# Banded attention: 128 queries of one head in a unit, scores over 64 rows of the array

## The chip, the cores and the metric

The kernel runs on one core of a Trainium2 chip. The metric is the device time of one execution in microseconds (us), as the median of several runs. All arithmetic is float32 or float32r.

## The reference, cut to what matters

The program is a two-layer encoder over 2048 sample tokens and 256 prompt tokens of width 1024. Layer 0 has two kinds of local attention side by side, neighbourhood attention over a grid (8 heads) and banded attention (8 query heads, 2 key heads); layer 1 is a latent attention over all tokens. The change touches the banded attention alone. For each block of 128 queries, each head sees the 384 keys of the block before, the block itself and the block behind:

```
s = einsum('bnqhgd,bnkhd->bnhgqk', qb, kb)          # head dimension d = 64
s = where(valid & (abs(rel) <= 128), s + t5_bias, NEG)
p = softmax(concat([s, sink]))[..., :-1]
o = einsum('bnhgqk,bnkhd->bnqhgd', p, vb)
```

Four query heads share one key head. At the two ends of each sequence a block has only two key blocks. The result is multiplied by a SiLU gate and goes, with the neighbourhood heads, into one output projection.

## The kernel before

The stages run one after the other: start (norm, modulation, transposes), projection of layer 0, local attention (`local_stage`, L674), output of layer 0, latents, gate and heads of layer 1, MLA, output of layer 1. Between stages the engines meet.

`local_stage` works through eight head pairs. Pairs 0 to 3 are neighbourhood attention, pairs 4 to 7 the banded (window) one. `local_units` (L123) lists the units in the order in which all engines take them: for each pair nine bands of 256 tokens, four units (slots) a band, so 36 units a pair and 288 in all. A unit of any kind ends as a matrix of 128 partitions by up to 384 keys:

- `score` on TensorE (L826 to L847) writes it to one of four PSUM banks (`SB`). A unit of the window part is 64 queries of both heads of the pair. The query tile `q` holds, for every 64 tokens, 128 columns: head 0 in rows 0 to 63 of the first 64 columns, head 1 in rows 64 to 127 of the other 64, zeros elsewhere (memsets L804 and L952). One product over 128 rows against `kT`, in which the shared key head stands twice, then gives both heads at once.
- `bias` on VectorE (L902) adds a table of mask and bias and takes the negated peak; ScalarE takes the exponential (L897); VectorE normalises (L930).
- `transpose` on TensorE (L849) turns each block of 128 keys, ScalarE copies the result (L891), `weigh` on TensorE (L859) multiplies with the values into `out_ps`, and `mix` on VectorE (L932) picks the rows of each head, multiplies with the gate and writes `mixed`.

On TensorE the order is written out in L873 to L879: the score of unit i, the transposes of unit i - 4 (`TL`), the weighing of unit i - 5. A float32 product is two instructions (records) in the trace.

The tables of a window pair are made by GpSimd (L813 to L822), `full` and `head`, once for each half `e` of the 128 queries of a tile: partition 0 to 63 is head 0, 64 to 127 head 1. Loads are issued by SyncE (`load`, L746): the next pair but one is loaded when the pair two before is stored (L783 to L790). Semaphore targets of the loads are `QK`, `BIAS` and `VG` (L726 to L728). The queries of the window heads lie in DRAM as `wb_q`, one row for each head dimension, heads in pairs.

Of the kernel before, what the change touches and what calls it, by code (L numbers as in the profile page):

```python
# [22 lines left out]
ALU = mybir.AluOpType  # L23
# [3 lines left out]
P = 128  # L27
# [10 lines left out]
NEG = -1e30  # L38
# [34 lines left out]
def shape_constants():  # L73
    c = np.arange(GRID_W)
    start = np.clip(c - WIN_W // 2, 0, GRID_W - WIN_W)
    col_ok = (c[None, :] >= start[:, None]) & (c[None, :] < start[:, None] + WIN_W)

    edge = np.full((2, 4, QC, 3, OFFSETS, KC), -NEG)
    for i, cb in enumerate((0, 1, 3)):
        ok = col_ok[cb * QC:(cb + 1) * QC, KEY_COL[cb]:KEY_COL[cb] + KC]  # L80
        edge[:, :, :, i] = np.where(ok, 0.0, -NEG)[None, None, :, None, :]
    inner = edge.copy()
    for r in range(4):
        for i, o in enumerate(range(-4, 8)):
            if not -4 <= o - r <= 3:
                inner[:, r, :, :, i] = -NEG
    rel = np.arange(384)[None, :] - 128 - np.arange(P)[:, None]
    wb = np.where(np.abs(rel) <= 128, 0.0, -NEG).reshape(2, HD, 3 * P)
    onehot = (t5_bucket(np.arange(RELS) - 255)[None, :] == np.arange(32)[:, None])
    inv = (1.0 / (10000.0 ** (np.arange(0, ROPE, 2, dtype=np.float32) / ROPE))).astype(np.float32)  # L90
    pos = np.concatenate([np.arange(SEQ_S), np.arange(SEQ_P)]).astype(np.float32)
    ang = (inv[:, None] * pos[None, :]).astype(np.float32)
    cos = np.concatenate([np.cos(ang)] * 2).astype(np.float32)
    sin = np.concatenate([-np.sin(ang), np.sin(ang)]).astype(np.float32)
    heads4 = lambda t: np.tile(t, (4, 1)) * np.float32(MLA_SCALE)
    wave = np.stack([np.concatenate([heads4(np.cos(ang))] * 2), np.concatenate([heads4(np.sin(ang)), heads4(-np.sin(ang))])], 1)
    return {
        "ident": np.eye(P),
        "zero_rows": np.zeros((P, 960)),
        "mask_edge": edge.reshape(P, -1),  # L100
        "mask_inner": inner.reshape(P, -1),
        "mask_window": np.concatenate([wb.transpose(1, 0, 2)] * 2),
        "onehot": onehot,
        "rope_k": np.concatenate([cos, sin]),
        "rope_q": wave,
    }
# [567 lines left out]
def local_stage(nc, a, m):  # L674
# [20 lines left out]
    with ExitStack() as ctx:  # L695
# [11 lines left out]
        tables = [[sb(f"table{k}{i}", [P, 3 * W]) for i in range(PB)] for k in range(2)]  # L707
        edge, inner = [[x[:, 0:9 * P].rearrange("p (i o c) -> p i o c", i=3, o=OFFSETS) for x in t] for t in tables]
        full, head = [[x[:, 0:2 * W].rearrange("p (h c) -> p h c", h=2) for x in t] for t in tables]
        mask_window = sb("mask_window", [P, 2, 3 * P])  # L710
        zero = sb("zero", [P, 1])
        raw_w = [x[:, 0:2].rearrange("p h o c -> p h (o c)") for x in raw]
        sink = [sb(f"sink{i}", [P, 1]) for i in range(PB)]
        biased, probs, probsT = sb("biased", [P, 3, W]), sb("probs", [P, TL + 1, W]), sb("probsT", [P, 2, 3 * P])
        negpeak, total, rtotal = sb("negpeak", [P, U]), sb("total", [P, U]), sb("rtotal", [P, U])
        score_ps = [ps(f"score{i}", [P, CH]) for i in range(SB)]
# [7 lines left out]
        probsT_done, pv_done, mixed_done = sem("probsT"), sem("pv"), sem("mixed")  # L724
        block = ctx.enter_context(nc.Block())
        VG = lambda pair: 16 * (17 if pair < 4 else 3)  # L726
        QK = lambda pair: 16 * (3 if pair < 4 else 4)
        BIAS = lambda pair: 16 * (24 if pair < 4 else 7 if pair == 4 else 6)  # L728
        so_far = lambda size, pair: sum(size(p) for p in range(pair % PB, pair + 1, PB))
        MASKS = 16 * 2  # L730
        SPLIT = 3 * BAND
# [12 lines left out]
        @block.sync  # L744
        def _(sp):
            def load(pair):  # L746
                pp, kv = pair % PB, (pair - 4) // 2
                if pair >= PB:
                    sp.wait_ge(mixed_done, mixed_to[groups_of[pair - PB][-1]])
                src = m.na_q[pair] if pair < 4 else m.wb_q[pair - 4]  # L750
                for lo, hi, done in ((0, SPLIT, m.ahead_in), (SPLIT, TOK, qk_in[0])) if pair == 0 else ((0, TOK, qk_in[pp]),):
                    for h in range(2):
                        rows = slice(h * HD, (h + 1) * HD)
                        sp.dma_start(q[pp][rows, lo // HD:hi // HD, h], src[rows, lo:hi].rearrange("p (u x) -> p u x", x=HD))\
                          .then_inc(done, 16)
                    if pair < 4:
                        sp.dma_start(kT[pp][:, lo:hi], m.na_k[pair, :, lo:hi]).then_inc(done, 16)
                if pair < 4:
                    if pair:
                        load_raw(sp, a, m, raw[pp], pair, bias_in[pp])  # L760
                else:
                    for h in range(2):
                        rows = slice(h * HD, (h + 1) * HD)
                        sp.dma_start(kT[pp][rows], m.wb_k[kv]).then_inc(qk_in[pp], 16)
                        for e in range(2):
                            off = (((pair - 4) * 2 + h) * P + e * HD) * WB_PITCH + WB_LEFT
                            sp.dma_start(raw_w[pp][rows, e], dram_ap(m.wb_skew, off, [[WB_PITCH, HD], [1, 3 * P]]))\
                              .then_inc(bias_in[pp], 16)
                        sp.dma_start(sink[pp][rows], dram_ap(a["wb_sink"], (pair - 4) * 2 + h, [[0, HD], [1, 1]]))\
                          .then_inc(bias_in[pp], 16)  # L770
                if pair == 4:
                    sp.dma_start(mask_window[:], a["mask_window"]).then_inc(bias_in[pp], 16)
                if 0 < pair < 4:
                    load_values(sp, pair)
                if pair >= 4:
                    for h in range(2):
                        sp.dma_start(v_w[pp][:, :, h * HD:(h + 1) * HD], m.wb_v[kv]).then_inc(vg_in[pp], 16)
                    sp.dma_start(gT[pp][:], m.wb_g[pair - 4]).then_inc(vg_in[pp], 16)

            for pair in range(PB):  # L780
                load(pair)
            for pair in range(PAIRS):
                groups_ = sorted(set(groups_of[pair]))  # L783
                cuts = [0, NB] if pair < PAIRS - 1 else [0, NB - 2, NB]
                for lo, hi in zip(cuts, cuts[1:]):
                    sp.wait_ge(mixed_done, mixed_to[groups_[hi - 1]])
                    sp.dma_start(m.mixT[pair, :, lo * BAND:hi * BAND], mixed[pair % PB][:, lo * BAND:hi * BAND])\
                      .then_inc(stored[pair % PB], 16)
                if pair + PB < PAIRS:
                    load(pair + PB)  # L790
            for pp in range(PB):
                sp.wait_ge(stored[pp], so_far(STORES, PAIRS - PB + pp))

        @block.gpsimd
        def _(pool):
# [3 lines left out]
            for pair in range(PAIRS):  # L799
# [7 lines left out]
                if pair < 4:  # L807
                    for table, mask in ((edge, mask_edge), (inner, mask_inner)):
                        if made:
                            pool.wait_ge(table_done, made)  # L810
                        nc.gpsimd.tensor_tensor(table[pp], mask[:], raw[pp][:], ALU.subtract).then_inc(table_done, 1)
                        made += 1
                else:  # L813
                    for e in range(2):
                        for table, c in ((full, 0), (head, P)):
                            pool.wait_ge(table_done, made)
                            nc.gpsimd.tensor_tensor(table[pp][:, e, KEY0:W - c], mask_window[:, e, c:3 * P], raw_w[pp][:, e, c:3 * P],
                                                    ALU.subtract).then_inc(table_done, 1)
                            pool.wait_ge(table_done, made + 1)
                            nc.gpsimd.tensor_tensor(table[pp][:, e, KEY0 - 1:KEY0], zero[:], sink[pp][:], ALU.subtract)\  # L820
                              .then_inc(table_done, 1)
                            made += 2  # L822

        @block.tensor
        def _(pe):
            def score(i):  # L826
# [11 lines left out]
                else:  # L838
                    pe.wait_ge(biased_done, i - SB + 1)
                dst = score_ps[i % SB][:, KEY0:KEY0 + n]  # L840
                lhsT = q[pp][:, 4 * u.at + u.slot].rearrange("p h x -> p (h x)")
                if u.window:
                    rhs = kT[pp][:, u.k0 * P:u.k0 * P + n]
                else:
                    rhs = kT[pp][:, u.k0 * BAND:(u.k0 + u.nk) * BAND].rearrange("p (r c) -> p r c", c=GRID_W)\
                        [:, :, KEY_COL[u.slot]:KEY_COL[u.slot] + KC]
                nc.tensor.matmul(dst, lhsT, rhs, start=True, stop=True).then_inc(scores_done, 1)  # L847
# [53 lines left out]
        def _(dve):  # L901
# [30 lines left out]
            def mix(i):  # L932
# [7 lines left out]
                for h in range(2):  # L940
                    rows, cols = slice(h * HD, (h + 1) * HD), slice(u.at * BAND, (u.at + 1) * BAND)
                    if u.window:
                        view = lambda x: x[rows, cols].rearrange("p (s x) -> p s x", s=4)
                        picked = src[rows, :].rearrange("p (s h x) -> p s h x", s=4, h=2)[:, :, h]
                    else:
                        view = lambda x: x[rows, cols].rearrange("p (r b c) -> p r b c", r=4, b=4)
                        picked = src[rows, :].rearrange("p (b h r c) -> p b h r c", b=4, h=2, r=4)[:, :, h]\
# [1357 lines left out]
```

## Time and profile before

| what | value |
|---|---|
| median of 3 runs | 3965.17 us (3965.05 to 3972.85) |
| span of the profiled execution | 3962.1 us |
| instructions | 48762 |
| busy share of the span: TensorE, its weight loads, VectorE, ScalarE, GpSimd | 95%, 75%, 61%, 50%, 20% |
| window part (pairs 4 to 7) | about 1043 to 1256 us of the span |

In the trace PE is TensorE's matmuls, PEld its weight loads, DVE VectorE, ACT ScalarE, POOL GpSimd and SPq the DMA queue of SyncE. A row of the order of time has its start, its length, engine, line, operation, output and inputs by the program's names, rows*columns of the weights, the shape of what is streamed, and a count where several are merged; in brackets stands idle time before it and what ended that. Starts are recorded, ends of matmuls are modelled, so the distance from one start to the next is the firmer number. "Granted clock" (PEclk) is the share of full speed at which TensorE may run.

### The profile page before, as it was taken

The page shows a single profiled execution, that of the slowest core. Times are in us where ns is not written, and L with a number is a line of the kernel's source. Part 1 is how long each engine was busy: PE and PEld are TensorE (multiplying, and loading weights), DVE is VectorE, ACT ScalarE, POOL GpSimd, SP SyncE. Part 2 cuts the span into 40 slices and gives each one's busy share as a digit, 9 for nine tenths or more (in the row PEclk, how much of TensorE's full clock was granted, in tenths as well). Part 3 has the DMA queues.
Part 4 walks back from the last instruction along what each step waited for, and adds up shares of the span by engine and source line. Part 5 has one row for each costly group of instructions (what it writes and reads, how often), then busy time and mean ns, then how long its engine had stood idle before and what let it go on. Part 6 is the DMA issues. An engine that isn't in the chain of part 4 may idle for free. (4 is left out here: it accounts for less than half of the span.)

```text
span 3962.1 us, 48762 instructions
## 1 busy us (share of the span) xinstructions
PE 3772.7 (95%) x17892; PEld 2986.1 (75%) x17892; DVE 2409.9 (61%) x4328; ACT 1999.5 (50%) x3279; POOL 788.3 (20%) x379
## 2 busy tenths in 40 slices
PE   6999999979998998899789999999999999999899
PEld 3788888868886885788567777777777777777687
DVE  4444443358776555644677777777777777776344
ACT  4333333346765213332246666666666666666621
POOL 0000000011000000000323433444344344434400
PEclk7999999989999998999889999999999999999999
DMA  5453321267662431233521111111111111110243
GB/s 203 146 117 122 107 85 43 61 143 147 132 129 90 138 121 33 91 123 117 173 79 39 36 40 37 40 37 34 36 40 37 26 35 39 40 36 19 92 140 124
DMA packets 294355, 329.86 MB, mean 83 GB/s; under 512 B 153479, under 2 KB 231951, under 8 KB 286503
## 3 DMA queue, kind: packets, MB, share of 16 engines
q1 hardware_dynamic: 280128, 316.23, 28.9%
q10 hardware_dynamic: 13991, 10.52, 1.3%
q8 instruction: 144, 2.36, 0.3%
q14 instruction: 92, 0.75, 0.1%
HBM read 214.74 MB, written 118.62 MB: 84 GB/s over the span
## 5 line engine op out<-in xcount | busy, mean ns | idle before, releaser
L2102 DVE TENSOR_REDUCE ml_peaks<-ml_aux 128x1 f32<-128x512 f32 x1024 | 698.7, 689 | 220.1 <-PE ml_aux L1881 219.2
L2040 ACT ACTIVATE ml_p_f<-ml_scores 128x1024 f32<-128x1024 f32 (+1 forms) x528 | 535.2, 1014 | 576.6 <-PE ml_scores L1881 576.6
L1865 POOL TENSOR_TENSOR ml_p_lo<-ml_p_f,ml_p_hi 128x1024 fp32r<-128x1024 f32 x256 | 615.7, 2405 | 1000.0 <-ACT ml_p_hi L2041 996.3
L2041 ACT ACTIVATE ml_p_hi<-ml_scores 128x1024 fp32r<-128x1024 f32 (+1 forms) x528 | 531.4, 1006 | 0.0
L2118 DVE TENSOR_TENSOR ml_p_lo<-ml_p_f,ml_p_hi 128x1024 fp32r<-128x1024 f32 (+1 forms) x272 | 352.9, 1298 | 288.4 <-ACT ml_p_hi L2041 267.2
L1881 PE MATMUL ml_aux<-ml_k_hi,ml_q_hi 96*128 96x512 f32 (+1 forms) x1056 | 419.5, 401 | 19.8 <-DVE ml_peaks L2102 13.0
L1881 PE MATMUL ml_scores<-ml_q_hi,ml_k_hi 97*128 97x512 f32 (+1 forms) x1056 | 414.9, 393 | 4.0 <-DMA ml_q_hi<-ml_peak_rows 4.0
L1881 PE MATMUL ml_out_ps<-ml_p_hi,ml_v_hi 128*128 128x512 f32 x1024 | 406.2, 397 | 12.6 <-POOL ml_p_lo L1865 12.4
L1881 PE MATMUL ml_scores<-ml_q_lo,ml_k_hi 97*128 97x512 f32 (+1 forms) x1056 | 414.4, 392 | 0.0
L1881 PE MATMUL ml_scores<-ml_q_hi,ml_k_lo 97*128 97x512 f32 (+1 forms) x1056 | 413.4, 391 | 0.0
L1881 PE MATMUL ml_out_ps<-ml_p_lo,ml_v_hi 128*128 128x512 f32 x1024 | 403.5, 394 | 0.0
L1881 PE MATMUL ml_out_ps<-ml_p_hi,ml_v_lo 128*64 128x512 f32 x1024 | 402.4, 393 | 0.0
L636 DVE TENSOR_TENSOR pr_x_lo<-hT,pr_x_hi 128x512 fp32r<-128x512 f32 (+1 forms) x280 | 178.4, 638 | 355.7 <-ACT pr_x_hi L623 354.9
L623 ACT ACTIVATE pr_x_hi<-hT 128x512 fp32r<-128x512 f32 (+1 forms) x280 | 164.7, 593 | 354.8 <-PE pr_ps L596 353.3
L596 PE MATMUL pr_ps<-pr_x_hi,pr_w_hi 128*128 128x512 f32 (+1 forms) x840 | 314.6, 375 | 5.8 <-DVE pr_x_lo L636 5.7
L596 PE MATMUL pr_ps<-pr_x_lo,pr_w_hi 128*128 128x512 f32 (+1 forms) x840 | 309.9, 369 | 0.0
L596 PE MATMUL pr_ps<-pr_x_hi,pr_w_lo 128*128 128x512 f32 (+1 forms) x840 | 309.7, 369 | 0.0
L1881 PEld LDWEIGHTS ml_aux<-ml_k_hi,ml_q_hi 96*128 96x128 f32 x1056 | 198.9, 189 | 89.5 <-DVE ml_peaks L2102 39.1
L1881 PEld LDWEIGHTS ml_out_ps<-ml_p_lo,ml_v_hi 128*128 128x128 f32 x1024 | 192.6, 188 | 97.3
L1881 PEld LDWEIGHTS ml_out_ps<-ml_p_hi,ml_v_hi 128*128 128x128 f32 x1024 | 194.2, 190 | 67.7 <-ACT ml_p_f L2040 18.3
L1881 PEld LDWEIGHTS ml_scores<-ml_q_hi,ml_k_hi 97*128 97x128 f32 x1056 | 200.3, 190 | 46.4 <-issue 4.2
L1881 PEld LDWEIGHTS ml_scores<-ml_q_lo,ml_k_hi 97*128 97x128 f32 x1056 | 201.2, 190 | 43.5
(226 smaller groups left out, 6898.5 us busy)
## 6 DMA issues: line engine op xcount, KB each, us to landing
o_raw<-mixT SPq DMA_DIRECT2D x36, 512.0 KB, 4.8
late_w<-in_ada_w SPq DMA_DIRECT2D x32, 512.0 KB, 3.7
pr_w_raw<-in_ev_w SPq DMA_DIRECT2D x6, 2048.0 KB, 8.2
x<-o_x SPq DMA_DIRECT2D x18, 512.0 KB, 3.1
v_heads<-gt_heads SPq DMA_DIRECT2D x36, 256.0 KB
ml_k_raw<-k_nope SPq DMA_DIRECT2D x16, 576.0 KB, 6.0
ml_v_raw<-v_heads SPq DMA_DIRECT2D x16, 576.0 KB, 5.4
ml_q_raw<-q_nope SPq DMA_DIRECT2D x16, 576.0 KB, 7.9
```

The lines of the kernel that those rows point to most:

```text
L596: last = nc.tensor.matmul(ps[e % BANKS][:, 0:width(n, f)], lhsT, rhs, start=(k == 0 and i == 0), stop=(k == KT - 1 and i == 2))
L623: nc.scalar.activation(hi, src, ACT.Copy).then_inc(hi_done, 1)
L636: nc.vector.tensor_tensor(lo, src, hi.bitcast(FP32), ALU.subtract).then_inc(lo_done, 1)
L1865: nc.gpsimd.tensor_tensor(p_lo[:, u % 3, 0:w], p_f[:, u % 2, 0:w], p_hi[:, u % 3, 0:w].bitcast(FP32), ALU.subtract).then_inc(lo_pool, 1)
L1881: return nc.tensor.matmul(dst, lhsT, rhs, start=start, stop=stop)
L2040: nc.scalar.activation(p_f[:, u % 2, 0:w], src[:, 0:w], ACT.Exp).then_inc(exp_done, 1)
L2041: nc.scalar.activation(p_hi[:, u % 3, 0:w], src[:, 0:w], ACT.Exp).then_inc(exp_done, 1)
L2102: nc.vector.reduce_max(peaks[:, 4 * t + c:4 * t + c + 1], src[:], AX.X).then_inc(peak_done, 1)
L2118: nc.vector.tensor_tensor(p_lo[:, u % 3, 0:w], p_f[:, u % 2, 0:w], p_hi[:, u % 3, 0:w].bitcast(FP32), ALU.subtract).then_inc(lo_vec, 1)
```

## The change

A unit of the window part becomes 128 queries of one head. Slots 0 and 1 of a band are heads 0 and 1 of its first tile of 128 queries, slots 2 and 3 those of the second. The query tile is used as plain 128 rows (`q_w`), head 0 in rows 0 to 63 and head 1 in rows 64 to 127, without zeros. The score of a unit takes the 64 rows of its head from `q_w` and `kT`: the product contracts over 64 rows, lower half for even and upper half for odd slots. Count and order of the instructions on TensorE stay as they are. The tables, the sinks and the mask are laid out by head and no longer by half tile, the loads change with them, and `mix` reads 128 columns at a time.

```diff
--- before.py
+++ after.py
@@ -85,7 +85,7 @@
             if not -4 <= o - r <= 3:
                 inner[:, r, :, :, i] = -NEG
     rel = np.arange(384)[None, :] - 128 - np.arange(P)[:, None]
-    wb = np.where(np.abs(rel) <= 128, 0.0, -NEG).reshape(2, HD, 3 * P)
+    wb = np.where(np.abs(rel) <= 128, 0.0, -NEG)
     onehot = (t5_bucket(np.arange(RELS) - 255)[None, :] == np.arange(32)[:, None])
     inv = (1.0 / (10000.0 ** (np.arange(0, ROPE, 2, dtype=np.float32) / ROPE))).astype(np.float32)
     pos = np.concatenate([np.arange(SEQ_S), np.arange(SEQ_P)]).astype(np.float32)
@@ -99,7 +99,7 @@
         "zero_rows": np.zeros((P, 960)),
         "mask_edge": edge.reshape(P, -1),
         "mask_inner": inner.reshape(P, -1),
-        "mask_window": np.concatenate([wb.transpose(1, 0, 2)] * 2),
+        "mask_window": wb,
         "onehot": onehot,
         "rope_k": np.concatenate([cos, sin]),
         "rope_q": wave,
@@ -707,10 +707,11 @@
         tables = [[sb(f"table{k}{i}", [P, 3 * W]) for i in range(PB)] for k in range(2)]
         edge, inner = [[x[:, 0:9 * P].rearrange("p (i o c) -> p i o c", i=3, o=OFFSETS) for x in t] for t in tables]
         full, head = [[x[:, 0:2 * W].rearrange("p (h c) -> p h c", h=2) for x in t] for t in tables]
-        mask_window = sb("mask_window", [P, 2, 3 * P])
+        mask_window = sb("mask_window", [P, 3 * P])
+        q_w = [x[:].rearrange("p u h x -> p (u h x)")[:, 0:TOK] for x in q]
         zero = sb("zero", [P, 1])
         raw_w = [x[:, 0:2].rearrange("p h o c -> p h (o c)") for x in raw]
-        sink = [sb(f"sink{i}", [P, 1]) for i in range(PB)]
+        sink = [sb(f"sink{i}", [P, 2]) for i in range(PB)]
         biased, probs, probsT = sb("biased", [P, 3, W]), sb("probs", [P, TL + 1, W]), sb("probsT", [P, 2, 3 * P])
         negpeak, total, rtotal = sb("negpeak", [P, U]), sb("total", [P, U]), sb("rtotal", [P, U])
         score_ps = [ps(f"score{i}", [P, CH]) for i in range(SB)]
@@ -724,8 +725,8 @@
         probsT_done, pv_done, mixed_done = sem("probsT"), sem("pv"), sem("mixed")
         block = ctx.enter_context(nc.Block())
         VG = lambda pair: 16 * (17 if pair < 4 else 3)
-        QK = lambda pair: 16 * (3 if pair < 4 else 4)
-        BIAS = lambda pair: 16 * (24 if pair < 4 else 7 if pair == 4 else 6)
+        QK = lambda pair: 16 * 3
+        BIAS = lambda pair: 16 * (24 if pair < 4 else 5 if pair == 4 else 4)
         so_far = lambda size, pair: sum(size(p) for p in range(pair % PB, pair + 1, PB))
         MASKS = 16 * 2
         SPLIT = 3 * BAND
@@ -747,11 +748,10 @@
                 pp, kv = pair % PB, (pair - 4) // 2
                 if pair >= PB:
                     sp.wait_ge(mixed_done, mixed_to[groups_of[pair - PB][-1]])
-                src = m.na_q[pair] if pair < 4 else m.wb_q[pair - 4]
                 for lo, hi, done in ((0, SPLIT, m.ahead_in), (SPLIT, TOK, qk_in[0])) if pair == 0 else ((0, TOK, qk_in[pp]),):
-                    for h in range(2):
+                    for h in range(2) if pair < 4 else ():
                         rows = slice(h * HD, (h + 1) * HD)
-                        sp.dma_start(q[pp][rows, lo // HD:hi // HD, h], src[rows, lo:hi].rearrange("p (u x) -> p u x", x=HD))\
+                        sp.dma_start(q[pp][rows, lo // HD:hi // HD, h], m.na_q[pair][rows, lo:hi].rearrange("p (u x) -> p u x", x=HD))\
                           .then_inc(done, 16)
                     if pair < 4:
                         sp.dma_start(kT[pp][:, lo:hi], m.na_k[pair, :, lo:hi]).then_inc(done, 16)
@@ -759,15 +759,13 @@
                     if pair:
                         load_raw(sp, a, m, raw[pp], pair, bias_in[pp])
                 else:
+                    sp.dma_start(q_w[pp], m.wb_q[pair - 4]).then_inc(qk_in[pp], 16)
                     for h in range(2):
-                        rows = slice(h * HD, (h + 1) * HD)
-                        sp.dma_start(kT[pp][rows], m.wb_k[kv]).then_inc(qk_in[pp], 16)
-                        for e in range(2):
-                            off = (((pair - 4) * 2 + h) * P + e * HD) * WB_PITCH + WB_LEFT
-                            sp.dma_start(raw_w[pp][rows, e], dram_ap(m.wb_skew, off, [[WB_PITCH, HD], [1, 3 * P]]))\
-                              .then_inc(bias_in[pp], 16)
-                        sp.dma_start(sink[pp][rows], dram_ap(a["wb_sink"], (pair - 4) * 2 + h, [[0, HD], [1, 1]]))\
+                        head = (pair - 4) * 2 + h
+                        sp.dma_start(kT[pp][h * HD:(h + 1) * HD], m.wb_k[kv]).then_inc(qk_in[pp], 16)
+                        sp.dma_start(raw_w[pp][:, h], dram_ap(m.wb_skew, head * P * WB_PITCH + WB_LEFT, [[WB_PITCH, P], [1, 3 * P]]))\
                           .then_inc(bias_in[pp], 16)
+                        sp.dma_start(sink[pp][:, h:h + 1], dram_ap(a["wb_sink"], head, [[0, P], [1, 1]])).then_inc(bias_in[pp], 16)
                 if pair == 4:
                     sp.dma_start(mask_window[:], a["mask_window"]).then_inc(bias_in[pp], 16)
                 if 0 < pair < 4:
@@ -811,13 +809,13 @@
                         nc.gpsimd.tensor_tensor(table[pp], mask[:], raw[pp][:], ALU.subtract).then_inc(table_done, 1)
                         made += 1
                 else:
-                    for e in range(2):
+                    for h in range(2):
                         for table, c in ((full, 0), (head, P)):
                             pool.wait_ge(table_done, made)
-                            nc.gpsimd.tensor_tensor(table[pp][:, e, KEY0:W - c], mask_window[:, e, c:3 * P], raw_w[pp][:, e, c:3 * P],
+                            nc.gpsimd.tensor_tensor(table[pp][:, h, KEY0:W - c], mask_window[:, c:3 * P], raw_w[pp][:, h, c:3 * P],
                                                     ALU.subtract).then_inc(table_done, 1)
                             pool.wait_ge(table_done, made + 1)
-                            nc.gpsimd.tensor_tensor(table[pp][:, e, KEY0 - 1:KEY0], zero[:], sink[pp][:], ALU.subtract)\
+                            nc.gpsimd.tensor_tensor(table[pp][:, h, KEY0 - 1:KEY0], zero[:], sink[pp][:, h:h + 1], ALU.subtract)\
                               .then_inc(table_done, 1)
                             made += 2
 
@@ -838,10 +836,11 @@
                 else:
                     pe.wait_ge(biased_done, i - SB + 1)
                 dst = score_ps[i % SB][:, KEY0:KEY0 + n]
-                lhsT = q[pp][:, 4 * u.at + u.slot].rearrange("p h x -> p (h x)")
                 if u.window:
-                    rhs = kT[pp][:, u.k0 * P:u.k0 * P + n]
+                    tile, rows = 2 * u.at + u.slot // 2, slice(u.slot % 2 * HD, (u.slot % 2 + 1) * HD)
+                    lhsT, rhs = q_w[pp][rows, tile * P:(tile + 1) * P], kT[pp][rows, u.k0 * P:u.k0 * P + n]
                 else:
+                    lhsT = q[pp][:, 4 * u.at + u.slot].rearrange("p h x -> p (h x)")
                     rhs = kT[pp][:, u.k0 * BAND:(u.k0 + u.nk) * BAND].rearrange("p (r c) -> p r c", c=GRID_W)\
                         [:, :, KEY_COL[u.slot]:KEY_COL[u.slot] + KC]
                 nc.tensor.matmul(dst, lhsT, rhs, start=True, stop=True).then_inc(scores_done, 1)
@@ -940,8 +939,8 @@
                 for h in range(2):
                     rows, cols = slice(h * HD, (h + 1) * HD), slice(u.at * BAND, (u.at + 1) * BAND)
                     if u.window:
-                        view = lambda x: x[rows, cols].rearrange("p (s x) -> p s x", s=4)
-                        picked = src[rows, :].rearrange("p (s h x) -> p s h x", s=4, h=2)[:, :, h]
+                        view = lambda x: x[rows, cols].rearrange("p (s x) -> p s x", s=2)
+                        picked = src[rows, :].rearrange("p (s h x) -> p s h x", s=2, h=2)[:, :, h]
                     else:
                         view = lambda x: x[rows, cols].rearrange("p (r b c) -> p r b c", r=4, b=4)
                         picked = src[rows, :].rearrange("p (b h r c) -> p b h r c", b=4, h=2, r=4)[:, :, h]\
```

## Rows read from the trace of the kernel before

**Rows 1.** The page, section 1: busy time and share of the span, PE first.

```profile
PE 3772.7 (95%) x17892; PEld 2986.1 (75%) x17892; DVE 2409.9 (61%) x4328; ACT 1999.5 (50%) x3279; POOL 788.3 (20%) x379
```

**Rows 2.** Stretch, length; busy us (count) of PE, PEld, DVE, ACT, POOL; PEclk, DMA, GB/s.

```profile
1043.21:1098.06 54.85, 54.85 (x374) 45.27 (x374) 41.81 (x162) 38.53 (x109) 4.27 (x8) 1.00 0.56 116
```

**Rows 3.** SyncE's queue in order of time: the stores that follow pairs 3 and 4.

```profile
1043.21 0.33 SPq L787 DMA_DIRECT2D mixT<-lc_mixed  x1
...
1098.06 0.33 SPq L787 DMA_DIRECT2D mixT<-lc_mixed  x1
```

**Rows 4.** PE in order of time: one unit with three key blocks, then the next.

```profile
1212.88 0.81 PE L847 MATMUL lc_score<-lc_k,lc_q 128*128 128x384 f32 x2
1213.52 0.49 PE L855 MATMUL lc_probsT_ps<-ident_sb,lc_probs 128*128 128x128 f32 x3
1213.85 0.83 PE L869 MATMUL lc_out<-lc_probsT,lc_v 128*128 128x128 f32 x6
1214.52 0.81 PE L847 MATMUL lc_score<-lc_k,lc_q 128*128 128x384 f32 x2
```

**Rows 5.** PE in order of time: one unit with two key blocks.

```profile
1197.97 0.60 PE L847 MATMUL lc_score<-lc_k,lc_q 128*128 128x256 f32 x2
...
1199.07 0.60 PE L847 MATMUL lc_score<-lc_k,lc_q 128*128 128x256 f32 x2
```

**Rows 6.** The weight loads (PEld) beside the unit of Rows 4.

```profile
1213.74 0.75 PEld L869 LDWEIGHTS lc_out<-lc_probsT,lc_v 128*128 128x128 f32 x6
1214.41 0.30 PEld L847 LDWEIGHTS lc_score<-lc_k,lc_q 128*128 128x128 f32 x2
1214.85 0.14 PEld L855 LDWEIGHTS lc_probsT_ps<-ident_sb,lc_probs 128*128 128x128 f32 x1
```

**Rows 7.** Groups by line, window part: busy us, mean ns, idle before.

```profile
L847 PE MATMUL lc_score<-lc_k,lc_q 128*128 128x384 f32 x168 | 68.1, 487 | 0.0
...
L855 PEld LDWEIGHTS lc_probsT_ps<-ident_sb,lc_probs 128*128 128x128 f32 x298 | 39.4, 141 | 28.6 <-issue 15.0
...
L847 PEld LDWEIGHTS lc_score<-lc_k,lc_q 128*128 128x128 f32 x216 | 32.8, 192 | 0.0
```

**Rows 8.** PE, output stage: float32r products, then full-height float32 transposes.

```profile
1334.84 0.62 PE L1093 MATMUL o_out<-o_w_lo,o_mix_hi 128*128 128x512 f32 x2
1335.29 0.62 PE L1093 MATMUL o_out<-o_w_hi,o_mix_lo 128*128 128x512 f32 x2
1335.75 1.03 PE L1079 MATMUL o_xT<-ident_sb,o_xn 128*128 128x128 f32 x8
```

**Rows 9.** PE, MLA stage: neighbours of 96 and of 97 rows.

```profile
2502.49 0.40 PE L1881 MATMUL ml_aux<-ml_k_hi,ml_q_hi 96*128 96x512 f32 x1
2502.72 0.40 PE L1881 MATMUL ml_scores<-ml_q_hi,ml_k_hi 97*128 97x512 f32 x1
```

**Rows 10.** PE, projection stage: two 2-row matmuls between full-height ones.

```profile
619.26 0.28 PE L596 MATMUL pr_ps<-pr_x_hi,pr_w_lo 128*128 128x256 f32 x1
619.47 1.12 PE L290 MATMUL late_ps<-late_rows,mod_pick 2*128 2x512 f32 x2
620.52 0.39 PE L596 MATMUL pr_ps<-pr_x_hi,pr_w_hi 128*128 128x256 f32 x1
620.74 0.28 PE L596 MATMUL pr_ps<-pr_x_lo,pr_w_hi 128*128 128x256 f32 x1
620.86 0.28 PE L596 MATMUL pr_ps<-pr_x_hi,pr_w_lo 128*128 128x256 f32 x1
```

**Rows 11.** The weight loads (PEld) of the same stretch as Rows 10.

```profile
619.46 0.29 PEld L290 LDWEIGHTS late_ps<-late_rows,mod_pick 2*128 2x128 f32 x2
620.51 0.19 PEld L596 LDWEIGHTS pr_ps<-pr_x_hi,pr_w_hi 128*128 128x128 f32 x1 [0.76 <-issue]
```

**Rows 12.** Busy time in stretches of the start stage, columns as in Rows 2.

```profile
80.00:100.00 20.00, 11.08 (x50) 8.71 (x48) 16.19 (x47) 13.31 (x34) 0.00 (x0) 0.58 0.12 49
100.00:120.00 20.00, 15.82 (x63) 13.02 (x64) 11.35 (x21) 8.83 (x16) 0.00 (x0) 0.82 0.05 10
```

## The prediction

> **What bounds the kernel now.** I began with the busy shares of the page: TensorE (PE) is busy 95% of the span [rows 1]. That number alone is weak, because ends of matmuls are modelled, so I went on to the one stretch that the change touches, the window part of the local stage (pairs 4 to 7). The stores of finished pairs in SyncE's queue mark its borders: the store of pair 3 is issued at 1043.21 us and that of pair 4 at 1098.06 us, so pair 4 took 54.85 us [rows 3]. In that stretch PE is busy for all of the 54.85 us, VectorE (DVE) for 41.81 us and ScalarE for 38.53 us, at the full granted clock of 1.00 [rows 2]. The two pairs after it have rows of the same kind, 54.85 and 54.86 us long and as full. The stretch is the same three times over, which is what a stage looks like when one engine's own rate sets it.
>
> The order of PE's work confirms this. A unit with three key blocks is two score matmuls (one float32 product appears as two records), three transposes and six weighing matmuls; it starts at 1212.88 and the next at 1214.52, so it takes 1.64 us: 0.64 for the score, 0.33 for the transposes, 0.67 for the weighing [rows 4]. A unit with two key blocks goes from 1197.97 to 1199.07, 1.10 us [rows 5]. A pair has 36 units; 8 of them have two blocks (the four tiles at the ends of the two sequences, two units for each), 28 have three: 28 x 1.64 + 8 x 1.10 = 54.7 us, against the 54.85 measured. So the window part is PE's stream with nothing between the instructions, and the idle time before the score matmuls is 0.0 [rows 7]. No load is waited for. Whatever lengthens PE's stream per unit is paid 144 times (4 pairs x 36), and nothing else in this stage is.
>
> The reader should see one more thing: why the stream has no gaps. The weights of the score are loaded from 1214.41 on, 0.11 us before the score matmul starts at 1214.52, while the last weighing matmul still runs; the weights of the first transpose are loaded at 1214.85, while the second score matmul runs [rows 6]. A load takes 0.11 us more for each further one (six take 0.75, one takes 0.192: 0.56 / 5) [rows 6, 7]. All of that is covered now.
>
> **The change part by part.** *Loads and tables.* For each window pair the query load becomes one transfer in place of two, and the bias loads two in place of four; the mask is half as large. These are issued a whole pair (54.85 us) ahead of their use, and PE waits for none of them [rows 3, 7]. Worth nothing, in either direction; if this cover were gone, loads would show up as idle time before the first score of a pair. GpSimd still makes eight table pieces for a pair from as many elements, 4.27 us of 54.85 [rows 2].
>
> *DVE and ScalarE.* Each unit still biases, exponentiates, normalises and copies as many elements. The mixing reads two runs of 128 columns in place of four of 64; even if it became somewhat dearer, DVE has 13 us to spare in a pair [rows 2]. Nothing.
>
> *The score matmul itself.* Both forms stream up to 384 key columns, twice. The nearest row for a short contraction is a float32 product with two rows and 512 columns: its two records take 1.05 us from their start to that of the next instruction [rows 10]. A full-height one of 384 columns takes 0.64 for two, so 512 would take 0.85. The short one is therefore no cheaper for having fewer rows; I count 0 saved.
>
> *The way in and out of the 64-row product.* Before, every PE instruction of a unit uses all 128 rows. After, the score uses rows 0 to 63 or 64 to 127, and the transposes and weighing before and behind it use all. The 2-row product stands in the same situation [rows 10, 11], and there four extras can be read. Going in: the full-height matmul at 619.26 has 0.12 us of streaming (the step from 620.74 to 620.86), but the next instruction starts 0.21 later: 0.09 extra. Inside: 1.05 against 0.85, 0.20 extra, which is the weight load that is no longer hidden (0.11; it starts at 619.46 with its matmul, not ahead of it) and about 0.09 until the full-height load may start (620.51). Coming out: 620.52 to 620.74 is 0.22 in place of 0.12, 0.10 extra, again a bare weight load. Together 0.39 us for one trip. Two rows exclude other readings. Going from float32r products to full-height float32 transposes costs nothing: 1334.84, 1335.29, 1335.75 are even steps [rows 8]. Going between 96 and 97 rows costs nothing either, 0.23 us for 512 columns of float32r [rows 9]; but those fill more than three quarters of the height. So it is the small tile that stops the load from running ahead.
>
> In the window unit the load behind the score is that of a transpose, which takes 141 ns where others take 192 [rows 7], so 0.05 less is laid bare on the way out: 0.39 - 0.05 = 0.34 us for each unit. The bounds are 0 (as between 96 and 97 rows) and 0.39, or with 0.02 of rounding in each of the two ways 0.43. I take 0.34, because the 2-row rows are nearest: a contraction that fits into half the height is like one that fits into a quarter, and the upper half cannot be reached at all as the beginning of a full column. 144 x 0.34 = 49 us. No other engine is late next: the unit would take 1.98 us, and DVE needs 41.81 / 36 = 1.16 us of it [rows 2]. Nothing behind the stage has slack to give back, since the output stage begins with what the last pair stores.
>
> The Trainium skill has a rule that speaks against this change: in "TensorEngine Tiling (Array Packing)", Key Properties, a change of the tiling mode (not merely of the tile) makes TensorE drain. It gives no price. By that rule the 64-row score would pay twice for each unit, as the 2-row rows do; the 0.09 us on each side of them agree with it.
>
> The trace's execution has a span of 3962.1 us; the median of the runs is 3965.2, 3 us more. 3962.1 + 49 = 4011 in the trace, and 3965.2 + 49 = 4014 in the runs.
>
> **The rivals.** *No mode at all (not slower).* A 64-row product is handled as the 96- and 97-row ones are: full-height instruction with idle rows, loads still ahead. For it: those rows are seamless [rows 9]. Against it: the 2-row rows, and the upper half. It decides if the load of the score's weights still starts before the score. Then 144 x 0 = 0, and the time is 3965.
>
> *Only the upper half.* Rows 0 to 63 go without a switch and only odd slots pay: 72 x 0.34 = 24.5, or 3990. The same time comes out if only one of the two sides is paid. The trace has no short product in an upper half.
>
> *The clock.* With more idle time the granted clock could fall. The start stage shows 0.82 and 0.58 of full speed as means of two stretches in which PE waited again and again for DVE, a mixture of the two levels 2.4 and 1.2 GHz [rows 12]. At a mean of 0.82 the unit would take 1.64 / 0.82 + 0.34 = 2.34, 0.70 more than now: 144 x 0.70 = 101, or 4066. Against it: those idle stretches were long waits, here they are gaps of a tenth of a microsecond.
>
> *Faster.* Two products in opposite halves could run beside each other, or a half-height one beside something else. If half of a score's 0.64 us were hidden, 144 x 0.32 = 46 us would go: 3919. Against it: between two scores stand transposes and weighing that use every row, in PE's order. The Trainium skill, "TensorEngine Tiling (Array Packing)", Theoretical Speedup, allows up to 2x for contractions of at most 64 rows; no run here shows it.
>
> **How the numbers follow.** Forecast 0.58 (4014, own range 4000 to 4027), half price 0.12, no cost 0.20, clock 0.05, faster 0.05. About 0.2%, 8 us, can be told from no change. The two likeliest cases that are not the forecast lie below it, so the range reaches down to them, 3960, and up to 144 x 0.43 = 62 us, 4027. Left out are the clock and a real gain, 0.10. Slower: 0.58 + 0.12 + 0.05 = 0.75; same 0.20; faster 0.05.
>
> **What would show it.** A pair of the window part takes 36 x 0.34 = 12 us more, 67 us in place of 54.85, while pairs 0 to 3 and every other stage keep their times. In PE's order the step from weighing to score to transposes grows by 0.09 + 0.11 + 0.09 + 0.05. The score's weight load starts with the score's matmul and not 0.11 before it. The granted clock stays 1.00. Equal gaps for even and odd slots speak for a mode, unequal ones for the upper half alone. I am wrong if a pair still takes 54.85 us, or if the score matmuls overlap their neighbours.

## The result and the profile after

The changed kernel takes 4012.4 us in the median of four runs (4002.8 to 4016.4), the kernel before 3965.9 (3965.1 to 3972.9, four runs): 1.0114 times as long, 95% interval 1.0098 to 1.0130. The forecast was 4014.

The busy shares of the page have hardly moved (compare [rows 1]):

```profile
PE 3818.8 (95%) x17892; PEld 2982.4 (75%) x17892; DVE 2411.4 (60%) x4328; ACT 1995.9 (50%) x3279; POOL 788.4 (20%) x379
```

They say nothing of the cause. The pairs do. These are the stores of pairs 3 and 4 in SyncE's queue, and the stretch between them (length; busy us and count of PE, PEld, DVE, ACT, POOL; granted clock, DMA share, GB/s):

```profile
1046.86 0.33 SPq L785 DMA_DIRECT2D mixT<-lc_mixed  x1
...
1114.05 0.33 SPq L785 DMA_DIRECT2D mixT<-lc_mixed  x1
```

```profile
1046.86:1114.05 67.19, 67.19 (x374) 44.95 (x374) 41.39 (x162) 37.47 (x108) 4.27 (x8) 1.00 0.36 95
```

A pair is 67.19 us long in place of 54.85 [rows 2, 3], and so are the next two, at the same granted clock of 1.00. DVE is busy for 41.39 us of it, as before. PE is drawn as busy throughout, because the modelled ends of its matmuls close the gaps; the starts show them. PE in order of time, and the weight loads beside it:

```profile
1251.17 0.91 PE L846 MATMUL lc_score<-lc_k,lc_q 64*128 64x384 f32 x2
1252.01 0.55 PE L854 MATMUL lc_probsT_ps<-ident_sb,lc_probs 128*128 128x128 f32 x3
1252.39 0.83 PE L868 MATMUL lc_out<-lc_probsT,lc_v 128*128 128x128 f32 x6
1253.16 0.91 PE L846 MATMUL lc_score<-lc_k,lc_q 64*128 64x384 f32 x2
1254.00 0.55 PE L854 MATMUL lc_probsT_ps<-ident_sb,lc_probs 128*128 128x128 f32 x3
```

```profile
1252.01 0.31 PEld L854 LDWEIGHTS lc_probsT_ps<-ident_sb,lc_probs 128*128 128x128 f32 x3 [0.55 <-issue]
1252.29 0.75 PEld L868 LDWEIGHTS lc_out<-lc_probsT,lc_v 128*128 128x128 f32 x6
1253.16 0.29 PEld L846 LDWEIGHTS lc_score<-lc_k,lc_q 64*128 64x128 f32 x2
```

A three-block unit goes from 1251.17 to 1253.16, 1.99 us; the next from there to 1255.14. Against [rows 4]: from the weighing (1252.39) to the score 0.77 where 0.67 stood, from the score (1253.16) to the transposes (1254.00) 0.84 where 0.64 stood, from the transposes to the weighing 0.38 where 0.33 stood. The score's weights are loaded from 1253.16, together with the score, and no longer 0.11 ahead of it; the first transpose's are loaded from 1252.01, with the transpose, where they used to run under the score [rows 6]. Even and odd slots pay alike: 1.99 and 1.98 us. The first scores of pair 4 already run beside the last units of pair 3 (seven of them start before the store at 1046.86), so pair 3's stretch holds some of the price too: 52.89 us against 51.35. Pairs 1 to 3 differ by about 1 us from kernel to kernel anyway (pair 3 took 52.38 in e1 below).

### The profile page after: what moved, and what is told of

Its sections match the earlier page's. It is cut to its first block and busy times, and to the rows that moved or that the text cites. A ratio compares the mean times of both kernels' runs of the same rounds, so it can differ in the third digit from the quotient of the medians.

```text
span 4001.1 us, 48750 instructions
## 1 busy us (share of the span) xinstructions
PE 3818.8 (95%) x17892; PEld 2982.4 (75%) x17892; DVE 2411.4 (60%) x4328; ACT 1995.9 (50%) x3279; POOL 788.4 (20%) x379
## 5 line engine op out<-in xcount | busy, mean ns | idle before, releaser
L846 PE MATMUL lc_score<-lc_k,lc_q 64*128 64x384 f32 (+4 forms) x576 | 230.6, 483 | 12.2 <-DMA lc_k<-na_k_dram 12.2
L919 DVE CUSTOM_DVE_ANT_0 lc_biased<-lc_score,lc_table 128x385 f32<-128x385 f32 (+4 forms) x288 | 147.4, 512 | 155.9 <-PE lc_score L846 148.1
```

The costliest lines, as they stand in the source:

```text
L919: nc.vector.tensor_tensor_reduce(out=into, in0=scores, in1=table, scale=1.0, scalar=3.0e38, op0=ALU.add, op1=ALU.min, accum_out=negpeak[:, ...
```

## The experiments

The measure is mostly the length of a window pair, read from the stores as above; within a kernel pairs 5 and 6 agree to 0.1 us (to 0.3 in e11, to 0.8 in e8), which is much firmer than the total, whose runs of one kernel differ by some 14 us. The kernel before was run again beside each group of experiments; its medians there are 3964.0 (e1 to e4), 3961.3 (e5, e6, e8, e9) and 3962.0 (e10, e11), and the ratios are taken to these.

| kernel | score of a unit | pairs 4, 5, 6, us | total, us |
|---|---|---|---|
| before | 128 rows, zeros | 54.85, 54.85, 54.86 | 3965.9 |
| after | 64 rows, halves in turn | 67.19, 67.18, 67.19 | 4012.4 |
| e1_full_height | 128 rows, zeros, new units | 55.29, 54.86, 54.85 | 3962.8 |
| e10_rows96 | even slots 96 rows, odd 128 | 55.31, 54.89, 54.89 | 3968.6 (one run) |
| e2_upper_only | even slots 128 rows, odd the upper 64 | 61.00, 61.01, 61.00 | 3986.7 (one run) |
| e3_lower_half | always the lower 64 | 67.19, 67.19, 67.19 | 4015.2 (one run) |
| e9_rows32 | always the lowest 32 | 67.11, 67.10, 67.11 | 4016.0 (one run) |
| e6_paired_full | 128 rows, two units in a row | 55.23, 55.23, 55.23 | 3969.6 (one run) |
| e5_paired_lower | lower 64, two units in a row | 61.37, 61.37, 61.37 | 3997.9 (one run) |
| e4_paired | opposite halves, two units in a row | 50.74, 50.74, 50.76 | 3943.6 |
| e8_weigh_tiled | e4 and weighing in column halves | 41.78, 42.70, 41.98 | 3940.2 |
| e11_tiled_window_only | the same, window pairs alone | 41.95, 42.19, 41.96 | 3911.8 |

**Is it the 64 rows, or the new unit around them?** e1_full_height keeps everything of the change but the height.

```diff
-                    lhsT, rhs = q_w[pp][rows, tile * P:(tile + 1) * P], kT[pp][rows, ...]
+                    rows = slice(0, P)
+                    lhsT, rhs = q_z[pp][rows, h * TOK + tile * P:h * TOK + (tile + 1) * P], kT[pp][rows, ...]
```

> The changed kernel in all but one thing: its units, tables, bias loads and mixing stay (128 queries of one head), but the queries stand with zeros in the rows of the other head, and the score contracts over all 128 rows. Theory (the way in and out of the 64-row product is paid): a window pair takes 54.85 us as before, a three-block unit 1.64 us, the score's weight load starts 0.11 us ahead of the score again; the total is that of the kernel before, 3966, within the few us by which runs differ. Rival (the new units, tables or mixing cost it): a pair stays at 67.2 us and the total near 4012.

Measured: pairs of 54.86 and 54.85 us, a total of 3962.8 us and a ratio to the kernel before of 0.9997 (interval 0.9987 to 1.0006). PE in order of time:

```profile
1212.63 0.81 PE L854 MATMUL lc_score<-lc_k,lc_q 128*128 128x384 f32 x2
1213.28 0.49 PE L862 MATMUL lc_probsT_ps<-ident_sb,lc_probs 128*128 128x128 f32 x3
1213.60 0.83 PE L876 MATMUL lc_out<-lc_probsT,lc_v 128*128 128x128 f32 x6
1214.27 0.81 PE L854 MATMUL lc_score<-lc_k,lc_q 128*128 128x384 f32 x2
```

These are the steps of [rows 4] again: 0.65, 0.32, 0.67. All of the loss lies in the 64 rows. The units, tables, bias loads and the mixing cost nothing, as priced. (The query load of the change, one transfer in place of two, is not in e1. It isn't in e3 below either, and e3 takes as long as the changed kernel, so the load is not what costs.)

Pair 4 took 55.29 us, 0.44 more. At its start GpSimd zeroes the queries of pair 5, and while that runs two of VectorE's normalisations take 1.58 and 1.72 us in place of 0.42; PE waits for the second. The zeroing belongs to the experiment, and pairs 5 and 6 are free of it:

```profile
1045.85 4.19 POOL L807 MEMSET lc_q<- 64x2304 f32 x2 [27.43 <-DVE lc_mixed L956]
1048.53 1.72 DVE L937 TENSOR_SCALAR lc_probs<-lc_probs,lc_rtotal 128x384 f32<-128x384 f32 x1
```

**Does it go with the number of units?** e2_upper_only lets only the odd slots use 64 rows (`rows = slice(h * HD, P)` in the line above).

> As e1_full_height, but odd slots (head 1) contract over rows 64 to 127 alone, even slots over all 128 rows. Theory: half of the units pay 0.34 us, so a pair takes 54.85 + 18 x 0.34 = 61.0 us and the total is some 3990. A price that belongs to the upper half alone, which would then be 0.68 a unit, keeps 67.2 us. No price of height gives 54.85.

Measured: 61.00 us a pair, 6.15 over 54.85 for 18 units, 0.342 each; 3986.7 in total. The price goes with each 64-row unit, and a full-height unit between two others does not make it dearer. In PE's order one sees both kinds (two-block scores here):

```profile
1213.34 0.83 PE L876 MATMUL lc_out<-lc_probsT,lc_v 128*128 128x128 f32 x6
1214.11 0.70 PE L854 MATMUL lc_score<-lc_k,lc_q 64*128 64x256 f32 x2
1214.73 0.55 PE L862 MATMUL lc_probsT_ps<-ident_sb,lc_probs 128*128 128x128 f32 x3
1215.12 0.83 PE L876 MATMUL lc_out<-lc_probsT,lc_v 128*128 128x128 f32 x6
1215.79 0.60 PE L854 MATMUL lc_score<-lc_k,lc_q 128*128 128x256 f32 x2
1216.22 0.49 PE L862 MATMUL lc_probsT_ps<-ident_sb,lc_probs 128*128 128x128 f32 x3
```

The 64-row score of 1214.11 starts 0.77 behind the weighing, and 0.62 pass until the transposes; the full one of 1215.79 starts 0.67 behind it, and 0.43 pass.

**Is it the height, or the change from half to half?** e3_lower_half puts the queries of both heads in rows 0 to 63.

```diff
+                    tile, h, rows = 2 * u.at + u.slot // 2, u.slot % 2, slice(0, HD)
+                    lhsT, rhs = q_low[pp][rows, h * TOK + tile * P:h * TOK + (tile + 1) * P], kT[pp][rows, ...]
```

> The changed kernel with the queries of both heads in rows 0 to 63 (two ranges of columns), so that every score contracts over the lower half. Theory (64 rows against 128 is what costs): 67.2 us a pair and 1.985 us a unit, total near 4012, as in the changed kernel. Rival (changing from one half to the other costs): 54.85 us a pair, 3966. Upper half alone costs: 54.85 as well.

Measured: 67.19 us a pair, to the hundredth what the changed kernel takes. Which half is used, and whether halves alternate, makes no difference.

**How small must the product be?** e9_rows32 uses rows 0 to 31, e10_rows96 rows 0 to 95 in the even slots.

> e3_lower_half with scores over rows 0 to 31 only, which leaves out half of each head's dimensions. If the price is that of any tile smaller than the array, and the 2-row product of the prediction was a fair stand-in, a pair stays at 67.2 us (1.985 us a unit). If the price goes with the height, it differs.

> As e1_full_height, but even slots contract over rows 0 to 95 (the last 32 hold zeros), odd slots over all 128. If the price comes with a tile smaller than the array and 96 rows are no such tile, as in the MLA stage of the kernel before, a pair takes 54.85 us. If any change of the number of rows costs, half of the units pay, 61.0 us.

Measured: 67.10 us with 32 rows; 54.89 with 96 rows beside 128. With the 2-row product of [rows 10] and the 96 and 97 rows of [rows 9], the picture is: 32 rows pay within 0.1 us a pair of what 64 do, and 96 pay nothing (54.89 against e1's 54.86). Heights between 64 and 96 were not run. The 96-row score is indistinguishable from its neighbours:

```profile
1212.15 0.81 PE L854 MATMUL lc_score<-lc_k,lc_q 128*128 128x384 f32 x2
1212.80 0.49 PE L862 MATMUL lc_probsT_ps<-ident_sb,lc_probs 128*128 128x128 f32 x3
1213.13 0.83 PE L876 MATMUL lc_out<-lc_probsT,lc_v 128*128 128x128 f32 x6
1213.80 0.81 PE L854 MATMUL lc_score<-lc_k,lc_q 96*128 96x384 f32 x2
1214.44 0.49 PE L862 MATMUL lc_probsT_ps<-ident_sb,lc_probs 128*128 128x128 f32 x3
```

**One trip for two units.** A trip is the way from full-height instructions into the small product and out again. e4_paired changes only TensorE's order.

```diff
-                if i < U:
+                if i < U and not UNITS[i].window:
                     score(i)
+                elif i < U and i % 2 == 0:
+                    score(i)
+                    score(i + 1)
```

> The changed kernel, but on TensorE the scores of an even and an odd slot follow each other, then come two transposes and two weighings in turn: one trip into 64 rows for two units, in opposite halves. If only the trip counts: 54.85 + 18 x 0.34 = 61.0 us a pair, total near 3990. If opposite halves also overlap where they meet (the second record of the first score beside the first record of the second): 18 x 0.32 = 5.8 us less, 55.3 a pair, near 3967. If the two scores run wholly beside each other: 18 x 0.64 = 11.5 less, 49.5 a pair, near 3945.

Measured: 50.74 us a pair and 3943.6 us (3941.3 to 3945.3): 0.9949 of the kernel before, interval 0.9934 to 0.9964. That is the third of the three expectations, the scores wholly beside each other. I had put 49.5 there and forgotten that a two-block score has only 0.44 us to hide: 54.85 + 18 x 0.34 - 14 x 0.64 - 4 x 0.44 = 50.3, and with the 0.4 that e6 shows for the order 50.6. The trace:

```profile
1152.29 0.92 PE L846 MATMUL lc_score<-lc_k,lc_q 64*128 64x384 f32 x4
1153.14 0.55 PE L854 MATMUL lc_probsT_ps<-ident_sb,lc_probs 128*128 128x128 f32 x3
1153.52 0.83 PE L868 MATMUL lc_out<-lc_probsT,lc_v 128*128 128x128 f32 x6
1154.19 0.49 PE L854 MATMUL lc_probsT_ps<-ident_sb,lc_probs 128*128 128x128 f32 x3
1154.52 0.83 PE L868 MATMUL lc_out<-lc_probsT,lc_v 128*128 128x128 f32 x6
1155.28 0.92 PE L846 MATMUL lc_score<-lc_k,lc_q 64*128 64x384 f32 x4
```

Four records of 384 columns take 0.85 us from their start to the transposes, as long as two did in the changed kernel (0.84). Asked for the instructions that run in two very short stretches, the trace shows that two records are under way from the start and four behind 1152.7 (minimum, median and maximum ns; first and last start):

```profile
L846 PE MATMUL lc_score<-lc_k,lc_q x2: 587/587/587, 1152.3 to 1152.3; 64*128 64x384 f32 x2
```

```profile
L846 PE MATMUL lc_score<-lc_k,lc_q x4: 482/535/587, 1152.3 to 1152.7; 64*128 64x384 f32 x4
```

The two that start together, at 1152.289 and 1152.296, are the first records of the two units' scores: neither signals that its score is done. The two behind them, at 1152.716 and 1152.723, are the second records, and both do.

**Controls.** e5_paired_lower has the same order with both scores in the lower half, e6_paired_full with 128 rows.

> Scores of two units in a row as in e4_paired, but both in rows 0 to 63 (the query layout of e3_lower_half). If the gain of e4_paired over the changed kernel (50.74 us a pair against 67.19) is one trip less plus opposite halves running beside each other, the same half can only have the first: 54.85 + 18 x 0.34 = 61.0 us a pair, total near 3990. If pairing alone made the gain (by whatever else), it stays at 50.7 and near 3943.

> Scores of two units in a row, both over all 128 rows with zeros (the query layout of e1_full_height). No trips and nothing to overlap: 54.85 us a pair, total near 3964. If the order by itself is worth something, a pair is shorter than 54.85.

Measured: 61.37 and 55.23 us a pair. The order by itself costs 0.38 us a pair (e6 against 54.85), one trip fewer for two units gives back 67.19 - 61.37 = 5.8 us (18 x 0.34 = 6.2 less the 0.38 of the order), and only opposite halves give the other 61.37 - 50.74 = 10.6. In the same half the four records follow each other, 1.48 us in place of 0.85:

```profile
1152.66 1.55 PE L846 MATMUL lc_score<-lc_k,lc_q 64*128 64x384 f32 x4
1154.14 0.55 PE L854 MATMUL lc_probsT_ps<-ident_sb,lc_probs 128*128 128x128 f32 x3
```

**The columns as well.** The weighing fills both halves of `out_ps` with the same values' columns although a unit needs one. e8_weigh_tiled takes 64 columns a unit.

```diff
+                    part = slice(u.slot % 2 * HD, (u.slot % 2 + 1) * HD) if u.window else slice(0, P)
+                    lhsT = v_w[pp][:, u.k0 + j, part] if u.window else v[pp][:, u.slot, u.k0 + j]
+                    last = nc.tensor.matmul(out_ps[u.group % 2][part, ...], lhsT, probsT[:, i % 4, ...], ...)
...
                     transpose(i - TL)
+                    transpose(i - TL + 1)
...
+                        for j in range(UNITS[w].nk):
+                            weigh(w, [j])
+                            weigh(w + 1, [j])
```

> e4_paired, with the other half of the array used as well in weighing: a unit's values are taken as 64 columns, head 0 into PSUM partitions 0 to 63 and head 1 into 64 to 127, the key blocks of two units in turn (two transposes, then the weighing of the two units before them; four buffers for the turned probabilities). The order is new in pairs 0 to 3 too. If two column halves run beside each other as two row halves do, two units lose 0.67 us of weighing and gain about 0.3 for the further change of tile: 2.99 - 0.37 = 2.6 us, 18 x 0.37 = 7 us less a pair, 44 a pair, total near 3915. DVE needs 1.16 us a unit, so it would be near its own limit of 42. If column halves do not overlap: 2.99 + 0.3, 56 a pair, total near 3966.

Measured: 41.8 to 42.7 us a window pair, below the 44 expected, but 3940.2 in total (ratio 0.9943, interval 0.9922 to 0.9963): pairs 1 to 3, where nothing can overlap, took 57.7, 58.1 and 54.8 us in place of some 52. e11_tiled_window_only keeps the new order for the window pairs alone.

> e8_weigh_tiled with its order of transposes and weighing in the window pairs alone; pairs 0 to 3 have the order of the kernel before, one unit at a time. In e8_weigh_tiled a window pair took about 42.1 us against 50.74 in e4_paired, but pairs 1 to 3 took 55 to 58 where 52 are usual. If that order was what cost there, pairs 0 to 3 are back at 52 and the window pairs stay at 42: 4 x (42.1 - 54.85) = -51, total near 3912. If four buffers for the turned probabilities were the cause, pairs 0 to 3 stay slow and the total is near 3938.

Measured: 3911.8 us (3905.2 to 3912.8), 0.9868 of the kernel before, interval 0.9852 to 0.9885; pairs 1 to 3 are back (51.7, 52.5, 51.0), so the order was what cost there and not the buffers. Two units and the start of the next, and the busy times of a stretch of the window part:

```profile
1151.17 0.92 PE L846 MATMUL lc_score<-lc_k,lc_q 64*128 64x384 f32 x4
1152.02 1.06 PE L854 MATMUL lc_probsT_ps<-ident_sb,lc_probs 128*128 128x128 f32 x6
1153.00 0.88 PE L869 MATMUL lc_out<-lc_probsT,lc_v 128*64 128x128 f32 x12
1153.81 0.92 PE L846 MATMUL lc_score<-lc_k,lc_q 64*128 64x384 f32 x4
```

```profile
1060.00:1180.00 120.00, 119.80 (x1060) 75.48 (x1056) 113.37 (x464) 102.93 (x310) 13.18 (x24) 1.00 0.54 138
```

Twelve weighing records take 0.81 us with the change of tile, where two units had 1.34 [rows 4]. Not every product with 64 columns of weights pays for a change of tile. In the MLA stage of the kernel before, float32r products of that size stand between full ones at even steps of 0.23 us:

```profile
2503.66 0.40 PE L1881 MATMUL ml_out_ps<-ml_p_hi,ml_v_hi 128*128 128x512 f32 x1
2503.90 0.39 PE L1881 MATMUL ml_out_ps<-ml_p_hi,ml_v_lo 128*64 128x512 f32 x1
2504.13 0.40 PE L1881 MATMUL ml_out_ps<-ml_p_lo,ml_v_hi 128*128 128x512 f32 x1
```

What sets the two cases apart was not tested, and no run takes a column half alone among full products. In e11 two units take 2.64 us; a pair of 36 units of 42 us is 1.17 a unit, and DVE, busy for 113.37 of 120 us, is the next limit. The loads of the transposes' weights wait for it now: of the waits in this stretch (us in total, times, longest)

```profile
PEld lc_probsT_ps L854 <- DVE lc_probs L942: 24.5, 52, 0.5
```

This is the fastest version measured, faster than both kernels.

## Why the prediction was right

**The bound.** PE's stream without gaps sets the window part [rows 2, 4, 5]: held. What was added to the stream lengthened each of the three measured pairs by 12.33 or 12.34 us; with the last pair taken to be like them that is 4 x 12.34 = 49.4 us against the 49 forecast.

**The loads, tables and the mixing at nothing.** Held: e1 has the new units and tables and takes what the kernel before takes; the mixing instruction takes 419 ns in the median before and 420 after.

**The score no cheaper.** Held: 0.84 us is 0.64 of streaming and 0.20 of trip; and 32 rows cost what 64 do, to 0.1 us a pair.

**The trip, 0.34 us.** Measured 12.34 / 36 = 0.343. By its parts: in 0.10 (forecast 0.09), inside 0.20 (0.20), out 0.05 (0.05). That each unit pays on both sides of its score agrees with the Trainium skill's rule on a change of the tiling mode ("TensorEngine Tiling (Array Packing)", Key Properties), which the prediction weighed. The runs add that 64 rows (e3) and 32 rows (e9) pay here and 96 (e10) do not. The 2-row rows were the right neighbour. The step that carried the forecast was to subtract there what belongs to the 192 ns load and not to a transpose's 141; without it the sum would have been 0.39 x 144 = 56. The bound of 0 from [rows 9] turned out to belong to products of 96 rows and more. (The prediction says that 96 and 97 rows fill more than three quarters of the height; 96 rows are three quarters exactly.)

**Not at all / upper half only / clock.** e3, e9 and e10 separate the first two: the lower half pays as well, 96 rows don't. The granted clock in the window part was 1.00 before and after.

**Faster.** As an account of this change it was wrong for the reason given: between two scores stand full-height instructions. But its mechanism exists. e4 shows it at its whole size, 0.64 us for two units, not the half that I had taken. The Trainium skill, "TensorE: Matmul & The Clock Gate", Part 3, What overlaps and what doesn't, says that matmuls start in program order. The kernel issues one score whole and then the other, and in e5 the first score's two records do stand ahead of the second's. In e4 the first record of the second score starts 0.007 us behind the first record of the first, and 0.42 ahead of that score's second. Taken record by record, that order does not hold here, and the measurement decides.

**The total.** In the profiled executions the span grew by 39.0 us only (3962.1 to 4001.1), not by 49. The difference lies where the change touches nothing, between the last output of the gate stage and the first score of the MLA stage (a row's times are first and last start):

```profile
L1484 ACT ACTIVATE gt_result<-gt_ps x40: 378/598/617, 1663.0 to 1886.1; 128x512 f32<-128x512 f32 x32, 128x256 f32<-128x256 f32 x8
```

```profile
L1881 PEld LDWEIGHTS ml_scores<-ml_q_hi,ml_k_hi x1056: 187/188/330, 2033.2 to 3739.1; 97*128 97x128 f32 x176
```

```profile
L1483 ACT ACTIVATE gt_result<-gt_ps x40: 378/598/617, 1712.6 to 1935.8; 128x512 f32<-128x512 f32 x32, 128x256 f32<-128x256 f32 x8
```

```profile
L1880 PEld LDWEIGHTS ml_scores<-ml_q_hi,ml_k_hi x1056: 187/188/330, 2071.4 to 3777.8; 97*128 97x128 f32 x176
```

Up to 1886.1 against 1935.8 the two are 49.7 apart (close to the 49.4 in part by luck: the store of pair 0, ahead of any window unit, already came 1.6 us later); from there to the first score it takes 147.1 us before and 135.6 after. The same code took between 140.0 and 147.3 us in the ten experiments, with no visible relation to what they changed. Within it ScalarE waits for stores to free the result buffers, for a shorter time in the changed kernel's trace (us in total, times, longest):

```profile
ACT hd_result L2064 <- DMA q_turned<-hd_result: 45.4, 9, 11.5
```

```profile
ACT hd_result L2063 <- DMA q_turned<-hd_result: 34.5, 8, 10.9
```

So the profiled execution of the changed kernel had a short heads stage, and it is the lowest of its four runs; the median, 46.5 us over that of before, is nearer to the 49. Why this wait differs from run to run I have not tested.

## What to carry to other kernels

A float32 product over 64 or 32 rows that stands alone between full-height instructions saves nothing and costs 0.34 us here, because no weight load runs ahead across the change of tile and about 0.1 us more passes on the way in and before the way out. Before halving a contraction, look at what stands before and behind it in TensorE's order: put two products in opposite halves next to each other, and the second is free (0.85 us for two scores, 0.84 for one). When a stage is bound by one engine's bare stream, price a change by the nearest neighbours of the same kind in the trace, however rare (here eight products of 2 rows by 512 columns, 16 of 17,892 matmul records), part by part, and not by busy shares.

## What the runs showed of the hardware that I had not expected

- Two float32 products in opposite row halves overlap completely, first record beside first and second beside second: 0.85 us for four records of 384 columns, against 1.48 in the same half.
- Column halves overlap too: twelve records of 128 columns by 64 columns of weights in 0.81 us with the change of tile, against 1.34 for full ones. Yet a single 128*64 float32r product among full ones in the MLA stage costs nothing extra.
- 32 rows and 64 rows pay nearly the same (67.10 and 67.19 us a pair); 96 rows pay nothing (54.89).
- While GpSimd zeroes a buffer, two of VectorE's normalisations take 1.58 and 1.72 us in place of 0.42 (e1). Why was not tested.
- The heads stage, in which ScalarE waits for stores, differs by 12 us (135.6 to 147.3) between executions of the same code, nearly as much as whole runs of one kernel differ.
